# Reordering one attention branch and one tail in a three-mixer transformer kernel

## The diff under test

In the first mixer the transposes of the compressed keys and values stand ahead of the third key panel (`a_w`), in banks 0 to 3 in place of 6, 7, 4, 5, and the ScalarE copies from them follow at once. The query transposes are split and moved ahead of the first `z` tile and behind the compression matmuls; the key transposes are split between `z` tiles. The 32 compressed score matmuls are issued four at a time between the parts of the sixth `z` tile. In the third block four `br_sb` tiles are issued between the last steps of the differential heads, the transposes of the differential outputs stand one tile later, and the wait of the output projection for the last two merged tiles moves to its third part. In the norms, two small sums move from GpSimd to VectorE.

```diff
@@ TensorE
             tm_panel(first["a_s"], hx(h_hi), hx(h_lo), (6, 7))
             pe.wait_ge(S["rp_free"], 6)
             pe.wait_ge(S["rp_act"], 6)
+            pe.wait_ge(S["rp_c"], 2)
+            head_transposes(0, 0, k_tiles(0, 4) + k_tiles(1, 4))
             tm_panel(first["a_w"], hx(h_hi), hx(h_lo), (4, 5))
             s = first["a_gl"]
             weights_ready(s)
+            pe.wait_ge(S["tq_c"], 4)
...
+            pe.wait_ge(S["rp_free"], 8)
+            pe.wait_ge(S["rp_act"], 8)
+            pe.wait_ge(S["rp_raw"], 4)
+            head_transposes(4, 0, q_tiles(0))
             z_tiles(0, za, 0, 1)
...
-            z_tiles(0, za, 1, 2)
-
-            pe.wait_ge(S["rp_free"], 8)
-            pe.wait_ge(S["rp_act"], 8)
-            pe.wait_ge(S["rp_c"], 2)
-            head_transposes(0, 0, k_tiles(0, 4))
-            pe.wait_ge(S["rp_free"], 10)
-            pe.wait_ge(S["rp_raw"], 4)
-            head_transposes(2, 0, k_tiles(1, 4) + q_tiles(0) + q_tiles(1))
-
-            pe.wait_ge(S["gates"], 1)
-            pe.wait_ge(S["tq_c"], 4)
             pe.wait_ge(S["cm_posw"], 1)
...
             last.then_inc(S["cm_ps"], 1)
+            pe.wait_ge(S["rp_free"], 10)
+            head_transposes(6, 0, q_tiles(1))
+            z_tiles(0, za, 1, 2)
+            pe.wait_ge(S["rp_out"], 2)
+            head_transposes(8, 0, k_tiles(2, 4))
             z_tiles(0, za, 2, 3)
-            pe.wait_ge(S["rp_out"], 4)
-            head_transposes(8, 0, k_tiles(2, 4) + k_tiles(3, 4))
-            z_tiles(0, za, 3, 4)
...
+            pe.wait_ge(S["rp_out"], 4)
+            head_transposes(10, 0, k_tiles(3, 4))
+            z_tiles(0, za, 3, 4)
...
+            def compressed_scores(a, b):
+                for i in range(a, b):
+                    qt, h = divmod(i, NH)
                     last = mm(ps[4 + qt][:, 32 * h:32 * h + 32], q_st[:, h // 2, h % 2, P * qt:P * qt + P],
                               kc[:, h // 4].rearrange("p i c -> p (i c)"), start=True, stop=True)
-            last.then_inc(S["cm_s"], 1)
+                return last
+
+            pe.wait_ge(S["z_free"], 4)
+            weights_ready(za + 5)
+            wh, wl = split(w_hi, za + 5), split(w_lo, za + 5)
+            for kt in range(KT):
+                last = three(ps[1][:, 0:T], wh[:, kt, :], wl[:, kt, :], tok(0, kt), tok(1, kt), kt == 0, kt == KT - 1)
+                scored = compressed_scores(4 * kt, 4 * kt + 4)
+            last.then_inc(S["sub_used"], 1)
+            scored.then_inc(S["cm_s"], 1)
...
+            def br_sb_tile(f):
+                if f < 2:
+                    pe.wait_ge(S["gt_t"], 15 + f)
+                elif f < 4:
+                    pe.wait_ge(S["d_p"], 13 + f)
+                else:
+                    pe.wait_ge(S["y_sb"], f - 3)
+                fm_tile(first["br_sb"] + f, om(o1_hi), om(o1_lo), ps[f % 4][:, 0:T])
...
+                if h >= 8:
+                    br_sb_tile(2 * h - 16)
                 if h >= 2:
                     d_pv(h - 2)
                 if h < 8:
                     gate_tile(2 * h)
                     gate_tile(2 * h + 1)
+                else:
+                    br_sb_tile(2 * h - 15)
                 if 1 <= h <= 8:
                     d_transposes(h - 1)
...
-            pe.wait_ge(S["y_df"], 8)
+            pe.wait_ge(S["y_df"], 6)
             out_projection(3, "mg_lo", 0, 2, first["c_out"], ox, (o1_hi, o1_lo))
@@ ScalarE
+                if n == "a_s":
+                    for i in range(4):
+                        c_copy(i, i // 2, i % 2)
...
-            for i in range(4):
-                c_copy(i, i // 2, i % 2)
-            for i in range(4):
-                q_hi(4 + i, 0, i // 2, i % 2)
@@ VectorE, norm_apply (its counterpart leaves GpSimd)
+                if tt == 0:
+                    dve.wait_ge(S["n_sq"], 4 * n + 2)
+                    V.tensor_scalar(st_var[:, c:c + 1], st_ss[:, n, 0, 0:1], st_ss[:, n, 0, 1:2], EPS, ALU.add, ALU.add).then_inc(S["n_ss"], 1)
```

More of the change, by code:

```diff
@@ L501, in head_transposes @@
                 for e, src in enumerate(srcs, e0):
-                    if phase == 0 and 4 <= e < 8:
-                        pe.wait_ge(S["tq_c"], e - 3)
-                    elif e >= 4:
+                    if e >= (4 if phase else 8):
                         pe.wait_ge(S["tq_dve"], 8 + e - 3 if phase else e - 7)
                     for j, t in enumerate(src):
-                        last = nc.tensor.transpose(tbank(e)[:, P * j:P * j + P], t, ident)
+                        last = nc.tensor.transpose((ps[e] if phase == 0 and e < 4 else tbank(e))[:, P * j:P * j + P], t, ident)
                     last.then_inc(S["tq_ps"], 1)
@@ L633, in out_projection @@
                         pe.wait_ge(S[ready], base + step * (q + 1))
+                    elif n == 3:
+                        pe.wait_ge(S["y_df"], 8)
                     weights_ready(s0 + q)
@@ L719, in _ @@
             last.then_inc(S["cm_ps2"], 1)
-            z_tiles(0, za, 4, 5)
+            pe.wait_ge(S["rp_out"], 4)
+            head_transposes(10, 0, k_tiles(3, 4))
+            z_tiles(0, za, 3, 4)
             pe.wait_ge(S["cm_k"], 1)
             nc.tensor.transpose(ps[3][:, 256:320], kcd, ident[0:64, 0:64]).then_inc(S["cm_ps3"], 1)
-            z_tiles(0, za, 5, 6)
+            z_tiles(0, za, 4, 5)
             pe.wait_ge(S["cm_kt"], 1)
-            for qt in range(2):
-                for h in range(NH):
+            def compressed_scores(a, b):
+                for i in range(a, b):
+                    qt, h = divmod(i, NH)
                     last = mm(ps[4 + qt][:, 32 * h:32 * h + 32], q_st[:, h // 2, h % 2, P * qt:P * qt + P],
                               kc[:, h // 4].rearrange("p i c -> p (i c)"), start=True, stop=True)
-            last.then_inc(S["cm_s"], 1)
+                return last
[7 more added lines that the diff above has]
+            scored.then_inc(S["cm_s"], 1)
             attention(0, za)
@@ L970, in odf_transposes @@
                         last.then_inc(S["ot_ps"], 1)
[L972 to L977, removed]
+            for f in range(4, 8):
+                br_sb_tile(f)
+                if f == 5:
                     odf_transposes()
@@ L1101, in c_copy @@
                 act.wait_ge(S["tq_ps"], e + 1)
-                b = tbank(e)[:, :].rearrange("p (g n) -> p g n", g=4)
+                b = ps[e][:, :].rearrange("p (g n) -> p g n", g=4)
                 nc.scalar.copy(kT[i][0:64, 0:4, P * tt:P * tt + P], b[0:64]).then_inc(S["act"], 1)
@@ L1206, in _ @@
             za = first["a_z"]
-            split_hi_to(za + 5)
+            for i in range(2):
+                q_hi(4 + i, 0, 0, i)
+            split_hi_to(za + 4)
             z_tanh(0, za, 0)
@@ L1210, in _ @@
             A(sm[:, 48:144], sm[:, 48:144], ACT.Tanh, scale=0.5).then_inc(S["gl_t"], 1)
-            split_hi_to(za + 6)
-            z_tanh(0, za, 1)
-            for i in range(4):
-                c_copy(i, i // 2, i % 2)
-            for i in range(4):
-                q_hi(4 + i, 0, i // 2, i % 2)
+            split_hi_to(za + 5)
+            q_hi(6, 0, 1, 0)
             act.wait_ge(S["cm_x"], 1)
             A(xg, xg, ACT.Tanh, scale=0.7978845608028654).then_inc(S["cm_t"], 1)
-            for i in range(4):
-                key_hi(8 + i, 0, i // 2, i % 2, 4)
-            for f in range(2, 6):
+            q_hi(7, 0, 1, 1)
+            z_tanh(0, za, 1)
+            split_hi_to(za + 6)
+            for i in range(2):
+                key_hi(8 + i, 0, 0, i, 4)
+            z_tanh(0, za, 2)
+            split_hi_to(za + 7)
+            for i in range(2):
+                key_hi(10 + i, 0, 1, i, 4)
+            for f in range(3, 6):
                 z_tanh(0, za, f)
@@ L1376, in _ @@
                     df_squares(h - 3)
-            split_hi_to(first["br_sb"] + RING - 1)
             for h in range(5, 8):
+                split_hi_to(first["br_sb"] + h - 5 + RING)
                 df_squares(h)
@@ L1456, in norm_apply @@
             def norm_apply(n, tt):
+                c = 2 * n + tt
+                if tt == 0:
+                    dve.wait_ge(S["n_sq"], 4 * n + 2)
+                    V.tensor_scalar(st_var[:, c:c + 1], st_ss[:, n, 0, 0:1], st_ss[:, n, 0, 1:2], EPS, ALU.add, ALU.add).then_inc(S["n_ss"], 1)
                 dve.wait_ge(S[f"ld_gain{n}"], 16)
                 dve.wait_ge(S["n_rstd"], 2 * n + tt + 1)
-                c = 2 * n + tt
                 for half in range(2):
@@ L1752, in _ @@
             za = first["a_z"]
-            split_lo_to(za + 5)
+            for i in range(2):
+                q_lo(4 + i, 0, i, 0, i)
             dve.wait_ge(S["gl_ps"], 1)
@@ L1760, in _ @@
             z_gate(0, 0)
-            split_lo_to(za + 6)
+            split_lo_to(za + 4)
             dve.wait_ge(S["gl_t"], 1)
             V.tensor_scalar(sm[:, 48:144], sm[:, 48:144], 0.5, 0.5, ALU.mult, ALU.add).then_inc(S["gates"], 1)
[L1764 to L1767, removed]
```

(50 more changed lines are left out.)

## The computation

```python
# first block: 16 heads of 64, 4 key groups, blocks of 32 tokens every 16
q, kc, vc, ks, vs, kw, vw, gl, z = split(h @ w_in)
q = rope(rms_norm(q, q_gain)); kc = rope(kc)
k_cmp = rms_norm(gelu((blocks(kc) + pos[0]) @ w1[0]) @ w2[0], k_gain[0])
v_cmp = gelu((blocks(vc) + pos[1]) @ w1[1]) @ w2[1]
pc = masked_softmax(q @ k_cmp.T * SCALE); o_cmp = pc @ v_cmp
o = sigmoid(gl)[0]*o_cmp + sigmoid(gl)[1]*o_slc + sigmoid(gl)[2]*o_win
x = x + (o * silu(z)) @ w_out
# third block
w = softmax(s[0]) - lam * softmax(s[1])          # differential, 8 heads
o_df = rmsnorm(w @ v, subln_g) * (1 - lam_init)
y_sb = o_sb @ w_br_sb;  y_df = o_df @ w_br_df
g = sigmoid(xn @ w_gate + b_gate)
h = h + (g[0]*y_sb + g[1]*y_df) @ w_out
h = h + (silu(norm(h) @ w_ffn_gate) * (norm(h) @ w_ffn_up)) @ w_ffn_down
return rmsnorm(h, norm_final_g)
```

## Baseline

| what | value |
|---|---|
| time, median of 3 runs | 863.3 us (863.28 to 864.46) |
| profiled execution, its time and its span | 866.21 us, 864.4 us |
| granted TensorE clock, mean | 0.978 |
| TensorE matmul busy | 814.2 us (94%) |
| TensorE weight load busy | 720.5 us (83%) |
| VectorE busy | 556.4 us (64%) |
| ScalarE busy | 428.6 us (50%) |
| GpSimd busy | 99.4 us (11%) |

### Its profile

The page is one execution under the profiler, slowest core; times in us unless marked ns, Lnnn a source line. Parts: engine busy times, 40 slices in busy tenths (PEclk is TensorE's granted clock), DMA queues, the critical chain, the costliest instruction groups (busy, mean ns, idle before and its releaser), DMA issues.

```text
span 864.4 us, 13779 instructions
## 1 busy us (share of the span) xinstructions
PE 814.2 (94%) x5402; PEld 720.5 (83%) x5402; DVE 556.4 (64%) x967; ACT 428.6 (50%) x820; POOL 99.4 (11%) x106
## 2 busy tenths in 40 slices
PE   4998989998989799999999999998999999999997
PEld 3777887776879587999988988888997788999995
DVE  5898667945897945345635657766675646555555
ACT  5445647944636735446526435553444435444443
POOL 1115014411312402000000000011000000000000
PEclk9999898999979999999999999998999999999999
DMA  8756110224533234553532534233544646655541
GB/s 310 206 178 220 51 48 1 99 74 141 160 119 110 66 122 133 166 189 113 167 112 78 167 108 136 99 108 119 187 151 143 196 146 222 200 192 191 188 155 49
DMA packets 93504, 121.42 MB, mean 140 GB/s; under 512 B 8760, under 2 KB 69616, under 8 KB 93440
## 3 DMA queue, kind: packets, MB, share of 16 engines
q1 hardware_dynamic: 92432, 117.80, 42.0%
q0 software_dynamic: 432, 1.57, 0.5%
q10 hardware_dynamic: 576, 1.17, 0.4%
HBM read 119.48 MB, written 1.05 MB: 139 GB/s over the span
## 4 chain that ended last, share of the span: by engine, by line
PE 77%; DVE 13%; issue 3%; ACT 3%; POOL 1%; POOLq 0%; DVEq 0%; ACTq 0%
PE bank L412 21%; PE bank L414 20%; PE bank L413 20%; DVE w_lo L1446 3%; PE bank L548 1%; PE bank L604 1%; DVE small L1537 1%; PE bank L920 1%; PE bank L562 1%; PE bank L419 1%; PE bank L418 1%; PE bank L542 1%; ACT tmp L1152 1%; DVE xres L1653 1%; ACT w_hi L1054 1%
## 5 line engine op out<-in xcount | busy, mean ns | idle before, releaser
L1446 DVE TENSOR_TENSOR w_lo<-raw,w_hi 128x1024 fp32r<-128x1024 f32 x216 | 265.7, 1237 | 140.4 <-ACT w_hi L1054 136.0
L1054 ACT CAST w_hi<-raw 128x1024 fp32r<-128x1024 f32 (+1 forms) x217 | 225.9, 1045 | 197.7 <-PE bank L414 176.0
L412 PE MATMUL bank<-h_hi,w_hi 128*128 128x256 f32 (+1 forms) x800 | 231.8, 290 | 4.0 <-DVE w_lo L1446 2.9
L413 PE MATMUL bank<-h_lo,w_hi 128*128 128x256 f32 (+1 forms) x800 | 228.6, 286 | 0.0
L414 PE MATMUL bank<-h_hi,w_lo 128*128 128x256 f32 (+1 forms) x800 | 227.9, 285 | 0.0
L412 PEld LDWEIGHTS bank<-h_hi,w_hi 128*128 128x128 f32 x800 | 152.7, 191 | 9.5 <-issue 6.7
L414 PEld LDWEIGHTS bank<-h_hi,w_lo 128*128 128x128 f32 x800 | 153.5, 192 | 0.0
L413 PEld LDWEIGHTS bank<-h_lo,w_hi 128*128 128x128 f32 x800 | 153.1, 191 | 0.4
L412 PE MATMUL bank<-w_hi,h_hi 128*128 128x512 f32 (+1 forms) x288 | 114.6, 398 | 9.1 <-DVE h_lo L1453 5.0
L414 PE MATMUL bank<-w_hi,h_lo 128*128 128x512 f32 (+1 forms) x288 | 112.3, 390 | 0.0
L413 PE MATMUL bank<-w_lo,h_hi 128*128 128x512 f32 (+1 forms) x288 | 112.0, 389 | 0.0
(11 more groups left out here) (311 smaller groups left out, 1233.2 us busy)
## 6 DMA issues: line engine op xcount, KB each, us to landing
raw<-in_w_in SPq DMA_DIRECT2D x24, 1024.0 KB, 5.1
raw<-in_a_w_in SPq DMA_DIRECT2D x14, 1024.0 KB, 5.5
raw<-in_w_ffn_gate SPq DMA_DIRECT2D x11, 1024.0 KB, 5.4
raw<-in_w_ffn_up SPq DMA_DIRECT2D x11, 1024.0 KB, 5.3
raw<-in_w_ffn_down SPq DMA_DIRECT2D x11, 1024.0 KB, 5.0
raw<-in_b_w_in SPq DMA_DIRECT2D x9, 1024.0 KB, 5.3
raw<-in_w_gate SPq DMA_DIRECT2D x8, 1024.0 KB, 5.3
raw<-in_a_w_out SPq DMA_DIRECT2D x4, 1024.0 KB, 5.1
```

Of the source, the lines that this page charges most:

```text
L412: mm(o, lh, rh, start=start, stop=False)
L413: mm(o, lh, rl, start=False, stop=False)
L1054: nc.scalar.copy(split(w_hi, s), rawsub(s)[0]).then_inc(S["hi_ready"], 1)
L1446: V.tensor_tensor(split(w_lo, s), rawsub(s)[0], split(w_hi, s).bitcast(F), ALU.subtract).then_inc(S["lo_ready"], 1)
```

## A guess before measuring

TensorE, 94% busy, was taken to bound the kernel, with its idle and lower-clock time to win. Terms of 4 + 1 + 1.5 + 4.5 + 0.9 + 0.8 = 12.7 us, less about 2 us, gave 852.5 us, range 847.5 to 858.

## On the chip

Run time went down by 1.8%.

The changed kernel takes 849.14 us (median of four runs, 847.66 to 850.17) against 863.88 us before on the same chip (863.28 to 865.9): 14.7 us less, a ratio of 0.9824 with a 95% interval of 0.98 to 0.9848.

The account below looks back on a forecast made before the run.

Parts of the forecast that it names:

- The eight ScalarE copies that TensorE waits for: First mixer, from 84 us: moving eight 0.58 us copies under the third key panel wins most of their stall, 4 us.
- the waits for the compressed key: First mixer, between 104 and 112 us: these TensorE waits shrink with the earlier start, 1 us.
- Scores between the parts of a wide tile: First mixer, 32 scores: alternating them with wide matmuls hides some weight loads and keeps the clock, 1.5 us.
- The tail: Differential tail, around 586 to 600 us: filler tiles win 4.5 of 5.6 us of idle time and lowered clock.
- The stall ahead of the output projection: From 643 to 648 us: TensorE's stall of 0.9 us ends with the shorter wait.
- Sums that move from GpSimd to VectorE: Sums moved between these engines are worth about 0.8 us in all.
- Two us taken back by a busy VectorE: VectorE, 7.35 of 8 us busy from 56 us, and unchanged idle from 122 to 132 us take back about 2 us.
- The way to a slower kernel: Copies ahead of weight splits on ScalarE starve z tiles, eight waits of about 1.7 us: 866 us; slower given 0.04.

## Review

### Why the prediction was right, and where it was not

The forecast was 852.5 us, 11 us faster, and the kernel takes 849.14 us against 863.88 us, 14.7 us faster. Direction and range held. The main cause is the one it named, time in which TensorE idles and the lowered clock behind it; the terms for the waits of the first mixer, 4 and 1 us, were too small for the 8.2 us they turned out to be, and were put down to one row of copies where several waits stood in a row. The time lies 1.6 us above the lower end of the range, as this error and the 2 us that were to be taken back point the same way.

**Where the time came from.** TensorE does the same 5402 matmuls; what went is its idle time in two places and the low clock there. With the whole first mixer put back in the order of before the kernel took 858.61 us, 9.5 us more; with the differential tail alone put back it took 854.03 us, 4.9 us more. In the two traces the first mixer is 9.66 us shorter, and its idle time and clock loss fall from 12.4 to 3.2 us; the tail with the wait behind it is 6.58 us shorter, and its loss falls from 6.6 to 0.1 us.

**The eight ScalarE copies that TensorE waits for, counted at 4 us, and the waits for the compressed key, 1 us.** This step failed by size and by reading. With the copies alone moved up, and the rest of the first mixer as before, the kernel took 855.35 us, 3.3 us less than the 858.61 us without. The full reordering with the scores still in one block took 850.39 us, so 5.0 us more came from what the forecast had at 1 us (8.2 us together, against 5). The reason is that the copies were only the first of several waits in a row. Once they were gone TensorE stood 3.7 us for the finished branch gates. Without that wait too TensorE's waits from 76 to 112 us fell only from 5.1 to 4.3 us: VectorE read the compression result still at 95.20 us, behind eight query subtractions of 5.74 us in all. (The kernel took 858.52 us, more than with the wait; in the traces this goes with low clocks further on, not with these waits.) With the query transposes and subtractions split it was read at 88.73 us, TensorE's waits from 76 to 112 us fell to 1.9 us, and the time to 852.26 us; with the key order changed too none is left. A wait in the trace of before was worth what the next one left of it; the change won because it moved all of them.

**Scores between the parts of a wide tile, 1.5 us, from hidden weight loads and a kept clock.** Half of the mechanism was wrong. Alternating hides nothing: eight rounds of four scores and three wide matmuls take 6.4 us, and the block and the wide tile apart 3.48 + 2.8 us. What is left is the clock: with the scores in one block and no gap ahead of them it fell to 0.72 for 6.14 us, 1.7 us lost, and with the scores spread out it stayed at 1.00. Even that is not certain to be won, as the clock behind the block stayed at 1.00 in one of six traces, with the query transposes split and the key order of before. In time this part alone is not resolved (850.39 against 849.14 us, with overlapping ranges).

**The tail, 4.5 us of idle time and clock.** Right in mechanism and size: 4.9 us by the medians. That the clock follows the idle time, which the forecast took from stretches that stand next to each other in the trace, was tested: with 23 matmuls that do no work in the waits of the tail put back, the clock stayed at 1.00 and the kernel took 851.62 us instead of 854.03, with ranges that touch.

**The stall ahead of the output projection, 0.9 us.** It is gone: 0.94 us idle in five before, none after, and none with the tail put back and the shorter wait kept, so it is the wait and not the order of the tail that removes it.

**Sums that move from GpSimd to VectorE, 0.8 us.** Too large by the two traces; no kernel tests it alone. From the first residual to the last weight subtraction ahead of the feed-forward panel the chain takes 13.28 us before (660.59 to 673.87) and 13.13 us after (643.86 to 656.99), 0.15 us for a norm; and at the end the sum now stands in VectorE's order ahead of a residual, so the last scaling starts 6.83 us after the last block of residuals begins, against 6.72 us before.

**Two us taken back by a busy VectorE.** They were not. VectorE is busy 7.6 of 8 us from 86 to 94 us in the changed kernel, and TensorE is not idle there; the idle 2.69 us at the start of attention, which the forecast left standing, even fell to 2.26 us.

**The way to a slower kernel, z tiles starved behind the copies on ScalarE.** It did not come: ScalarE was busy 9.47 of 13.15 us under the third panel, and TensorE did not wait for weights between 76 and 112 us.

### What to carry to other kernels

A wait that ends last hides the ones behind it: before sizing the removal of one, follow what the engine needs next, on every engine in its own order, and count only up to the next of them. Price idle time of TensorE together with the clock of the stretch behind it, which in the tail cost more than the idle time itself (2.2 us idle, 3.4 us of clock), and put any useful wide matmul into such gaps. Alternating narrow matmuls with wide ones kept the clock here and hid no weight loads, where each wide matmul loaded weights of its own. And compare more than one trace before a change of a few microseconds is put down to a cause: a low clock at the start of attention, 3 us of it, stood in seven of the nine traces and not in the other two.

### What was not expected of the hardware

The clock can fall without any idle time ahead of it: 32 matmuls of 32 columns in 3.48 us of unbroken work were followed by 0.72 for 6.14 us. It need not: behind the same 32 matmuls, in the kernel with the query transposes split and the key order of before, it was 1.00 for 8 us, although TensorE had waited 1.9 us shortly ahead of them. And matmuls that do no work kept the clock at 1.00 where it had been 0.61 and 0.68, and the kernel took 851.62 against 854.03 us, with ranges that touch. Dropping the wait for the branch gates made the time 3.2 us longer (858.52 against 855.35 us) while the scores started half a microsecond earlier. In the traces this goes with a clock of 0.89 instead of 1.00 for the 30 us behind 118 us and of 0.83 instead of 1.00 from 250 to 260 us; why it fell there in the one and not in the other stays open.
